# Routing of a mixture of experts: seven idle products, a first slab in two halves, an earlier second choice

**Trace summary.** The page is one execution under the profiler, slowest core; times in us unless marked ns, Lnnn a source line. Parts: engine busy times, 40 slices in busy tenths (PEclk is TensorE's granted clock), DMA queues, the critical chain, the costliest instruction groups (busy, mean ns, idle before and its releaser), DMA issues.

```text
span 1867.2 us, 31800 instructions
## 1 busy us (share of the span) xinstructions
PE 1827.8 (98%) x12215; PEld 1606.9 (86%) x12215; DVE 1345.5 (72%) x1985; ACT 949.1 (51%) x1501; POOL 0.2 (0%) x4
## 2 busy tenths in 40 slices
PE   7999999999999999999999999999999989999997
PEld 5777777776978999999999999999998977777786
DVE  5889999986777766676667676677777663347797
ACT  4335765753346654455445554455555452336675
POOL 0000000000000000000000000000000000000000
PEclk9999999999999999999999999999999989999999
DMA  9957997976411465665666366665646447779894
GB/s 322 290 182 232 305 279 226 303 239 199 119 46 47 136 195 167 185 192 172 185 184 190 105 181 179 183 190 170 177 131 176 137 155 268 280 282 353 296 360 191
DMA packets 516044, 383.21 MB, mean 205 GB/s; under 512 B 13769, under 2 KB 473170, under 8 KB 515794
## 3 DMA queue, kind: packets, MB, share of 16 engines
q1 hardware_dynamic: 515408, 381.25, 66.0%
q10 hardware_dynamic: 514, 0.30, 0.1%
HBM read 380.45 MB, written 1.05 MB: 204 GB/s over the span
## 4 chain that ended last, share of the span: by engine, by line
PE 85%; DVE 7%; ACT 3%; DMA 2%; issue 2%; SPq 1%; ACTq 0%; DVEq 0%
PE ps L2602 17%; PE ps L2604 16%; PE ps L2603 16%; PE ps L3337 3%; PE ps L3339 3%; PE ps L3338 3%; DVE macc L1737 2%; PE ps L2615 2%; PE ps L2616 2%; PE ps L2617 2%; PE ps L3367 2%; PE ps L3365 2%; PE ps L3366 2%; DVE lo L1620 2%; DMA modw<-in_w_mod 1%
## 5 line engine op out<-in xcount | busy, mean ns | idle before, releaser
L2602 PE MATMUL ps<-nhi,hi 128*128 128x258 f32 (+2 forms) x1904 | 582.8, 306 | 0.0
L2604 PE MATMUL ps<-nhi,lo 128*128 128x258 f32 (+2 forms) x1904 | 581.5, 305 | 0.0
L2603 PE MATMUL ps<-nlo,hi 128*128 128x258 f32 (+2 forms) x1904 | 579.5, 304 | 0.0
L1620 DVE TENSOR_TENSOR lo<-raw,hi 128x1024 fp32r<-128x1024 f32 (+2 forms) x387 | 459.8, 1190 | 108.2 <-ACT hi L1073 107.4
L1073 ACT ACTIVATE hi<-raw 128x1024 fp32r<-128x1024 f32 (+2 forms) x388 | 395.7, 1024 | 230.4 <-PE ps L2604 172.2
L2602 PEld LDWEIGHTS ps<-nhi,hi 128*128 128x128 f32 x1904 | 361.3, 190 | 25.0 <-issue 7.6
L2604 PEld LDWEIGHTS ps<-nhi,lo 128*128 128x128 f32 x1904 | 360.5, 189 | 16.0
L2603 PEld LDWEIGHTS ps<-nlo,hi 128*128 128x128 f32 x1904 | 360.5, 189 | 15.6
L2602 PE MATMUL ps<-hhi,hi 128*128 128x256 f32 (+1 forms) x576 | 177.4, 308 | 0.0
L2604 PE MATMUL ps<-hhi,lo 128*128 128x256 f32 (+1 forms) x576 | 176.8, 307 | 0.0
L2603 PE MATMUL ps<-hlo,hi 128*128 128x256 f32 (+1 forms) x576 | 176.7, 307 | 0.0
(11 more groups left out here) (449 smaller groups left out, 2997.1 us busy)
## 6 DMA issues: line engine op xcount, KB each, us to landing
raw<-in_ffn_w_gu SPq DMA_DIRECT2D x176, 512.0 KB, 4.6
modw<-in_w_mod SPq DMA_DIRECT2D x56, 1024.0 KB, 7.2
raw<-in_ffn_w_d SPq DMA_DIRECT2D x64, 512.0 KB, 4.2
raw<-in_w_in SPq DMA_DIRECT2D x36, 512.0 KB, 4.6
raw<-in_w_exp_gate SPq DMA_DIRECT2D x32, 512.0 KB, 6.8
raw_more<-in_w_exp_gate SPq DMA_DIRECT2D x32, 512.0 KB, 8.0
raw<-in_w_exp_up SPq DMA_DIRECT2D x32, 512.0 KB, 7.4
raw_more<-in_w_exp_up SPq DMA_DIRECT2D x32, 512.0 KB, 5.6
```

Of the source, the lines that this page charges most:

```text
L1620: v.tensor_tensor(lo[:, s], raw[:, s], hi[:, s].bitcast(F32), ALU.subtract).then_inc(lo_ready, 1)
L2602: pe.matmul(bank(u, T), w_hi(u, k), h_, start=(k == 0), stop=False)
L2603: pe.matmul(bank(u, T), w_hi(u, k), l_, start=False, stop=False)
L2604: ins = pe.matmul(bank(u, T), w_lo(u, k), h_, start=False, stop=(k == nk - 1))
```

**Old kernel.**

| | before |
|---|---|
| median of 3 runs | 1869.95 us |
| the profiled execution | 1868.98 us, span 1867.2 us |
| TensorE (PE) busy | 1827.8 us, 98% of the span |
| VectorE (DVE) busy | 1345.5 us, 72% |
| ScalarE (ACT) busy | 949.1 us, 51% |
| mean granted clock of TensorE | 0.993 |
| DMA | 383.21 MB, mean 205 GB/s |

**Computes.**

```python
group_logits = xt @ w_group_router + b_group_router
p_group, g_sel = lax.top_k(softmax(group_logits), 1)
expert_logits = (xt @ w_expert_router + b_expert_router).reshape(n_tok, 4, 4)
in_group = take_along_axis(expert_logits, g_sel[:, :, None], axis=1)[:, 0]
top_vals, top_idx = lax.top_k(in_group, 2)
gate = softmax(top_vals) * p_group
...
for e in range(16):
    hidden = silu(xt @ w_exp_gate[e]) * (xt @ w_exp_up[e])
    y = y + combine[:, e:e + 1] * (hidden @ w_exp_down[e])
```

**Patch.** There are four edits. Three products whose result nobody reads go into TensorE's program ahead of the wait for the choice of groups, and four behind the count products; they multiply the identity matrix by a 128x512 chunk into a bank of PSUM that is free. The first gate slab is loaded, copied into its high part, subtracted and waited for in two halves of 512 columns. The second choice moves, on VectorE, from behind the four first slabs to a place behind the second of them (its exponential on ScalarE likewise, to a place behind the third); the order of the two middle groups moves behind the slot weights. The hidden rows of the first expert, for the two large blocks, are computed two steps sooner, ahead of the splits of the next expert's third and fourth slabs.

```diff
@@ -1021,6 +1021,12 @@
                     sp.wait_ge(moe_used, i - RAWS + 1)
                 sp.dma_start(raw_slab(i), src).then_inc(slot_landed[i % RAWS], 16)
 
+            def first_load():
+
+                w = expert_rows(t["w_exp_gate_2"], 0, 0)
+                for j in range(2):
+                    sp.dma_start(raw_slab(0)[:, j * 512:(j + 1) * 512], w[:, :, j]).then_inc((S["in_router"], slot_landed[0])[j], 16)
+
             def up_load(t_, c, b):
 
                 w = expert_rows(t["w_exp_gate_2"] if c < 4 else t["w_exp_up_2"], t_, b)
@@ -1040,7 +1046,10 @@
                         if t_ == half == 0 and b:
                             group_at(3, 2)
                         for c in range(4 * half, 4 * half + 4):
-                            up_load(t_, c, b)
+                            if t_ == half == b == c == 0:
+                                first_load()
+                            else:
+                                up_load(t_, c, b)
                 if t_:
                     for b in (1, 0):
                         for c in range(DOWN_SLABS):
@@ -1551,14 +1560,24 @@
                     at = side(b) * D + n * 512
                     nc.scalar.activation(uhi[:, at:at + 512], bank(Y_BANK[b] + n), ACT.Copy).then_inc(S["yo_hi"], 1)
 
+            def first_split_hi():
+
+                for j, landed_ in enumerate((S["in_router"], slot_landed[0])):
+                    act.wait_ge(landed_, (112, 48)[j])
+                    nc.scalar.activation(ring(True, 0)[:, j * 512:(j + 1) * 512], raw_slab(0)[:, j * 512:(j + 1) * 512], ACT.Copy).then_inc((S["xt_hi"], moe_hi)[j], 1)
+
             for i in range(4):
                 gather_hi(2 * i, True)
                 gather_hi(2 * i + 1, True)
-                moe_split_hi(i)
+                if i == 0:
+                    first_split_hi()
+                else:
+                    moe_split_hi(i)
+                if i == 2:
+                    act.wait_ge(S["rt_e2"], 1)
+                    nc.scalar.activation(tn("e2", 2), tn("d", 2), ACT.Exp).then_inc(S["rt_e2"], 1)
             act.wait_ge(S["sm_ps"], 1)
             nc.scalar.activation(smat[:, :], ps[:, 4 * 512:4 * 512 + 5 * SEQ], ACT.Copy).then_inc(S["sm_done"], 1)
-            act.wait_ge(S["rt_e2"], 1)
-            nc.scalar.activation(tn("e2", 2), tn("d", 2), ACT.Exp).then_inc(S["rt_e2"], 1)
 
             def moe_step(t_, m):
 
@@ -2460,23 +2479,33 @@
                 dve.wait_ge(moe_hi, q + 1)
                 v.tensor_tensor(ring(False, q), raw_slab(i), ring(True, q).bitcast(F32), ALU.subtract).then_inc(moe_lo, 1)
 
+            def first_split_lo():
+
+                for j, hi_ in enumerate((S["xt_hi"], moe_hi)):
+                    dve.wait_ge(hi_, (5, 1)[j])
+                    part = slice(j * 512, (j + 1) * 512)
+                    v.tensor_tensor(ring(False, 0)[:, part], raw_slab(0)[:, part], ring(True, 0)[:, part].bitcast(F32), ALU.subtract).then_inc((S["xt_lo"], moe_lo)[j], 1)
+
+            def second_choice():
+
+                spread = tn("spread", 32).rearrange("p (h j g) -> p h j g", h=2, j=4)
+                link(v.tensor_tensor(spread, l3[:, :, 4:20].rearrange("p h (g j) -> p h j g", g=4), group.unsqueeze(2).to_broadcast([P, 2, 4, 4]), ALU.mult))
+                link(v.reduce_sum(tn2("in", 4), spread, AX_X))
+                link(best(tn2("in", 4), tn2("one", 4), "v1"))
+                link(v.scalar_tensor_tensor(out=tn2("in", 4), in0=tn2("one", 4), scalar=-BIG, in1=tn2("in", 4), op0=ALU.mult, op1=ALU.add))
+                link(best(tn2("in", 4), tn2("two", 4), "v2"))
+                v.tensor_tensor(tn("d", 2), tn("v2", 2), tn("v1", 2), ALU.subtract).then_inc(S["rt_e2"], 1)
+
             for i in range(4):
                 gather_lo(2 * i, True)
                 gather_lo(2 * i + 1, True)
-                moe_split_lo(i)
+                if i == 0:
+                    first_split_lo()
+                else:
+                    moe_split_lo(i)
                 if i == 1:
                     place_tokens(SLOTS_FIRST, SLOTS)
-            spread = tn("spread", 32).rearrange("p (h j g) -> p h j g", h=2, j=4)
-            link(v.tensor_tensor(spread, l3[:, :, 4:20].rearrange("p h (g j) -> p h j g", g=4), group.unsqueeze(2).to_broadcast([P, 2, 4, 4]), ALU.mult))
-            link(v.reduce_sum(tn2("in", 4), spread, AX_X))
-            link(best(tn2("in", 4), tn2("one", 4), "v1"))
-            link(v.scalar_tensor_tensor(out=tn2("in", 4), in0=tn2("one", 4), scalar=-BIG, in1=tn2("in", 4), op0=ALU.mult, op1=ALU.add))
-            link(best(tn2("in", 4), tn2("two", 4), "v2"))
-            v.tensor_tensor(tn("d", 2), tn("v2", 2), tn("v1", 2), ALU.subtract).then_inc(S["rt_e2"], 1)
-            link(v.tensor_tensor(tn("low", 1), most, fewest, ALU.min))
-            link(v.tensor_tensor(tn("high", 1), most, fewest, ALU.max))
-            link(v.scalar_tensor_tensor(out=tn("mid", 2), in0=slot_row("two"), scalar=tn("low", 1), in1=slot_row("two"), op0=ALU.is_ge, op1=ALU.add))
-            v.scalar_tensor_tensor(out=order[:, 1:3], in0=tn("mid", 2), scalar=tn("high", 1), in1=tn("mid", 2), op0=ALU.is_ge, op1=ALU.add).then_inc(S["rt_order"], 1)
+                    second_choice()
             w5 = tn2("w5", 5)
             dve.wait_ge(S["rt_exp"], 2)
             dve.wait_ge(S["rt_e2"], 2)
@@ -2487,6 +2516,10 @@
             link(v.tensor_tensor(tn2("two", 4), tn2("two", 4), tn2("g2", 1).to_broadcast([P, 2, 4]), ALU.mult))
             v.tensor_copy(w5[:, :, 4:5], tn2("rstd", 1))
             v.tensor_tensor(w5[:, :, 0:4], tn2("one", 4), tn2("two", 4), ALU.add).then_inc(S["rt_weights"], 1)
+            link(v.tensor_tensor(tn("low", 1), most, fewest, ALU.min))
+            link(v.tensor_tensor(tn("high", 1), most, fewest, ALU.max))
+            link(v.scalar_tensor_tensor(out=tn("mid", 2), in0=slot_row("two"), scalar=tn("low", 1), in1=slot_row("two"), op0=ALU.is_ge, op1=ALU.add))
+            v.scalar_tensor_tensor(out=order[:, 1:3], in0=tn("mid", 2), scalar=tn("high", 1), in1=tn("mid", 2), op0=ALU.is_ge, op1=ALU.add).then_inc(S["rt_order"], 1)
 
             def slot_weights():
 
@@ -2541,8 +2574,9 @@
                     slot_weights()
                     for k in range(KD):
                         gather_lo(k, False)
+                if t_ == 1 and m == 2:
+                    hidden(0, (1, 0), up_index(0, 7, 0) + 1)
                 if t_ == 1 and m == 4:
-                    hidden(0, (1, 0), up_index(0, 7, 0) + 1)
                     hidden_lo(0, (1, 0))
                 if t_ == 1 and m == 5:
                     hidden(0, (SMALL,), up_index(0, 7, 1) + 1)
@@ -3279,13 +3313,19 @@
                   side=lambda c: chunk_rows(c - 1) if c else None)
             chunk_rows(KD - 1)
 
-
+            def idle_products_late(n):
+
+                for _ in range(n):
+                    pe.matmul(bank(2), const("ident"), chunk(xs, 0), start=True, stop=True)
+
+            idle_products_late(3)
             pe.wait_ge(S["rt_onehot"], 1)
             group = tn("group", 16)
             before, ones = const("keep", P), const("ones")
             pe.matmul(bank(0, 12), before, group[:, 4:16], start=True, stop=False)
             pe.matmul(bank(0, 12), ones, group[:, 0:12], start=False, stop=False)
             pe.matmul(bank(0, 4, 8), ones, group[:, 4:8], start=False, stop=True).then_inc(S["rt_counts"], 1)
+            idle_products_late(4)
 
             def gather(k, first):
 
@@ -3324,7 +3364,10 @@
             def up_slab(t_, c, b_):
 
                 i = up_index(t_, c, b_)
-                h_, l_ = slab_split(i)
+                if i:
+                    h_, l_ = slab_split(i)
+                else:
+                    h_, l_ = ring(True, 0), ring(False, 0)
                 for b in blocks_in(t_, b_):
                     if 2 <= t_ < IN_GROUP + 2 and c == 0 and GATE_BANK[b] == Y_BANK[SMALL]:
                         pe.wait_ge(S["ys_added"], t_ - 1)
@@ -3332,6 +3375,8 @@
                         pe.wait_ge(S["m_silu"], blocks_before(t_) + silu_order(t_).index(0) + 1)
                     o = gate_of(b) if c < 4 else up_of(b)
                     for j in range(2):
+                        if i == 0:
+                            pe.wait_ge((S["xt_lo"], moe_lo)[j], (5, 1)[j])
                         k = 2 * (c % 4) + j
                         xh, xl = (x[:, k * XG_SLOTS + b * P:k * XG_SLOTS + (b + 1) * P] for x in (xghi, xglo))
                         pe.matmul(o, xh, h_[:, j * 512:(j + 1) * 512], start=(k == 0), stop=False)
```

**Effect.** The kernel needs nearly the same time, 0.17% less.

With the change the kernel takes 1866.47 us, median of 20 runs (1863.92 to 1869.31); the kernel before takes 1869.68 us, median of 20 runs beside them. The ratio is 0.9983 with a 95% interval of 0.9978 to 0.9989: faster by 3.2 us, by the interval 2.1 to 4.1 us.

A forecast was written before the change was run, and what follows sets the result against it. The prediction took TensorE to bound the routing stage and all behind it. Its terms summed as 2.7 - 1.0 + 0.7 + 1.2 = 3.6 us won, so 1866.4 us, range 1865.0 to 1868.5.

The forecast's parts named there:

- gain of 2.7 us at the first expert product: Start of the first expert product: filled waits, faster gathers and counts, and a split first slab bring it some 2.7 us sooner.
- TensorE as the bound of the stage: Routing stage and all behind it: TensorE sets the pace, waiting only 10.1 us in all, so earlier gains reach the end.
- The clock: Ahead of the first expert product: idle products hold full clock, gathers take 1.8 instead of 3.6 us, counts half a microsecond less.
- the halves: First slab loaded and processed in two parts: takes about half of TensorE's 1.2 us wait for its low part.
- The wait of about 1 us behind the second choice: Slabs 2 and 3: the 2.8 us choice on VectorE now precedes their gathers and splits, costing TensorE about 1 us.
- The weights, 0.7 us: TensorE's 0.7 us wait for the weights goes, in exchange for the waiting at slabs 2 and 3.
- The hidden rows, 1.2 us: First expert: computing its hidden rows earlier removes TensorE's last wait, 1.2 us.

**Why the prediction came out at the right total.**

The prediction was 1866.4 us, the measured median 1866.47 us. The total is right, partly by luck. The prediction added a gain of 2.7 us at the first expert product, a loss of 1.0 us ahead of the third slab, and gains of 0.7 us at the weights and 1.2 us at the hidden rows, 3.6 us in all. In the traces these stretches gave 2.24, -1.70, 0.84 and 0.49 us, 1.87 us in all. The timed 3.2 us holds some 1.3 us that no term of the prediction stands for.

**The main cause of the gain.** In the traces it is the earlier hidden rows. From the start of ScalarE's copy of the second expert's first slab to that expert's first product it took 10.15 us in all three traces with the hidden rows behind the splits (before, with the idle products as the only edit, and the change with the hidden rows put back). It took 8.57 to 8.62 us in four of the five traces with the hidden rows moved, and 9.03 us in the fifth (the change with the second choice put back), where VectorE waited 0.39 us for TensorE. That is 1.58 of the 1.87 us by which the traced stage became shorter. The timed runs agree, but none is clear by itself: the hidden rows as the only edit gave a ratio of 0.9992 (0.9984 to 1.0001), the change without them 0.9990 (0.9979 to 1.0001), the whole change 0.9983 (0.9978 to 0.9989).

It is not the clock that the seven idle products hold. Without them the kernel took 1867.53 us against 1870.04 us before (ratio 0.9979, interval 0.9969 to 0.9990), no less a gain than the whole change has, and TensorE reached its sums of the slot weights, behind the first four slabs, 27.71 us after the last router product, with them 27.73 us, before the change 29.11 us. As the only edit they gave 0.9988 (0.9978 to 0.9997); on top of the others no gain of theirs could be seen. Nor is a gain shown for the earlier second choice: with it put back the ratio was 0.9983, that of the change. The copy and subtraction of the first slab in halves were not put back by themselves.

**TensorE as the bound of the stage, so that time won before 1553 us reaches the end whole.** Of the end this held: from the second expert's first product to the end of the span both kernels take 311.35 us, within 0.01 us. Inside the stage it did not hold. Of 2.24 us won at the first expert product 0.54 us were left at the third slab; the prediction had allowed for a loss of 1.0 us there, and 1.70 us went. Of 1.38 us won at the weight sums 0.29 us were left at the copy of the second expert's first slab (47.09 us after the last router product instead of 47.38 us), for which ScalarE waited on the DMA. From there the splits and hidden rows on VectorE set the pace, and not TensorE.

**The clock, put at 1.8 us for the gathers and half a microsecond for the counts, and the halves, put at half of 1.2 us.** These three make 2.9 us, where the prediction wrote 2.7 us. The mechanism of the clock is as said: the waits are filled, the granted clock stays at 1.00 (2.4 GHz) where it was 0.50 (1.2 GHz), the first gather starts 0.44 us sooner. The Trainium skill (TensorE: Matmul & The Clock Gate, Part 1) says that the gate follows how busy the engine has been of late; the traces agree at the first gathers, with 1.00 behind filled waits and 0.50 behind empty ones, and not at a later stretch, where the clock fell although the records show TensorE busy. But faster gathers only meet the first slab sooner. With the idle products as the only edit, TensorE waited 2.7 us for that slab's low part instead of 1.2 us, and the first expert product came 0.5 us sooner. The halves take most of that longer wait away: with all edits the product came another 1.74 us sooner. So the clock was put too high and the halves too low, and the two errors nearly cancelled at this place.

**The wait of about 1 us behind the second choice.** The wait was there, 1.3 us ahead of the third slab, and the second choice has its part in it: with it put back, TensorE did not wait ahead of the third slab. What the prediction lacked is the other part, the late second slab. With the first slab loaded by one DMA again, and the second choice left where the change has it, the wait fell to 0.3 us and the second expert began 1.1 us sooner. The load in two DMAs of 256 KB is what made the second slab land late: ScalarE waited 1.1 to 2.9 us for it in three traces that have this load at the full clock (the change, and the change with the hidden rows or the second choice put back), and not at all with the whole load. The prediction held the halves for a gain only. The Trainium skill (DMA: Bandwidth & Descriptors, Bandwidth) advises to batch DMAs into large transfers; the traces agree in direction: the rate dipped to 131 to 187 GB/s behind the halves and stayed at 292 GB/s or more in the slices behind the whole slab, up to the end of the stream.

**The weights, 0.7 us.** This wait went, as forecast. Before the change it was:

```profile
PE ps L3420 <- DVE tiny L2489: 0.7, 1, 0.7
```

**The hidden rows, 1.2 us.** The direction was right and the size too small: read from the copy of the second expert's first slab, the edit is worth 1.58 us. TensorE's wait for the hidden rows went, but a wait of 1.0 us appeared at the first product of the second expert, which the prediction left out. In TensorE's program that product stands behind a wait for the low part of the hidden rows, and VectorE computes it behind the two slab splits that the edit moved back (timeline after the change: the splits, the low part, the product):

```profile
1551.90 2.35 DVE L2480 TENSOR_TENSOR nlo<-raw,nlo 128x1024 fp32r<-128x1024 f32 x2
...
1554.17 1.28 DVE L2547 TENSOR_TENSOR mh_lo<-ps,mh_hi 128x512 fp32r<-128x512 f32 x2
...
1555.55 0.47 PE L3382 MATMUL ps<-hi,xghi 128*128 128x512 f32 x1 [0.98 <-issue]
```

**What stays open.** The traced stage shows 1.9 us of the 3.2 us; the interval of the timed runs begins at 2.1 us. The granted clock of the timed runs hints at the rest. Its mean was 0.9927 and 0.9930 in 35 and 23 runs of the kernel before, and 0.9963 in the 20 runs of the change. The half clock at the counts and first gathers, 5.1 us of lost clock in the trace before, makes 0.0027 of that, which leaves 0.0006 to 0.0009. Among runs of one of these kernels, a mean lower by 0.001 went with 1.0 to 1.6 us more. If the clock falls outside that stretch came more rarely, that would be worth 0.6 to 1.4 us, an estimate from these numbers. Which edit makes them rarer, and whether it is more than chance, is not shown. Single traces differ: in five of the six experiments' traces the clock also fell at the second gather, which it did in neither of the two compared traces. Why so little of the time won at the weight sums reaches the second expert's first slab is open too.

**What to carry to other kernels.**

Look first for what sets the start of the next stage. Here it was a slab's landing and the in-order work of VectorE behind it, so moving one operation there was worth 1.58 us, while 1.38 us won earlier shrank to 0.29 us. Filling a wait with idle products is worth at most what the work behind it was held up by the clock; ask what that work meets next, here a slab that is still to land, to be copied and to be subtracted. The load that was cut up here to bring its first part sooner was paid for by the slab behind it: cut the copies and the waits, and keep the DMA whole until the trace shows that the next slab does not mind. When an operation is moved ahead of others on an in-order engine, follow those others to their own readers, as each moved wait may come back there.

**What the hardware showed.**

The clock fell at the second gather in five of eight traces. In the kernel without idle products TensorE was busy without a pause through the 20 products of the weight sums and into the gather when the clock fell, at about 1531 us (windows of that kernel, then one of the same stretch after the change, where it did not fall; the granted clock stands third from the right):

```profile
1527.00:1530.00 3.00, 3.00 (x25) 2.82 (x24) 2.36 (x2) 1.41 (x2) 0.00 (x0) 1.00 0.06 21
1530.00:1532.00 2.00, 2.00 (x14) 2.00 (x14) 0.76 (x3) 1.11 (x4) 0.00 (x0) 0.85 0.00 0
1532.00:1534.00 2.00, 2.00 (x9) 2.00 (x9) 1.06 (x3) 1.29 (x5) 0.00 (x0) 0.50 0.00 0
```

```profile
1532.00:1534.00 2.00, 2.00 (x16) 2.00 (x15) 1.70 (x4) 2.00 (x8) 0.00 (x0) 1.00 0.00 0
```

The cost shows in the counts, 9 products in 2 us against 16. Such a fall cost 1.7 us of clock, in one trace 3.4 us, about as much as the change won in its traced stage, so one trace of each kernel cannot settle a difference of this size; timed runs and milestones read from a common start have to stand beside it.
